# Attention scores split over two row groups, and the head norm's reciprocal root moved from ACT to Newton steps on DVE

## The diff under test

- **Scores.** The cached zeros of `qz` and POOL's copies go. A half's scores are computed with 64 partitions: half m of queries and keys where they lie (`near`), and a second copy of the same half in the other 64 partitions (`far`), so that two row groups of the array have work at once. Keys 0 to 511 go through the `near` group and keys 512 to 1023 through the `far` group, in matmuls of 256 columns by turns, then the cached keys through `near`. The context step uses `near` alone.
- **Swapped copies.** For each head POOL orders four transfers (`swap_halves`) that copy the queries' and the second half of the keys' partitions 0 to 63 to 64 to 127 and the other way round, into one of two buffers. The buffers lie in a slot of `ring` (`swap_unit`), which the weights of the experts of layer 1 get back at the end of the attention.
- **Scale.** The factor 0.125 moves from the exponential and the negated maximum into the copy of the queries (ACT, `project_odd`); the maximum is negated in the reduction.
- **Mix.** e0 is no longer scaled: the factor of e1 takes sum0/sum1 in, and the reciprocal of sum0 multiplies the product with the values when DVE copies it out.
- **Head norm.** ACT's root and DVE's reciprocal go; DVE computes the reciprocal root with a first guess on the bits (two operations) and four Newton steps (three each).

```diff
+        swap_unit = unit(None)
         outo_units = w_units(a["w_out_odd"][0], [0, 512])
...
-        qz = misc[:, 1152:1664].rearrange("p (b m t) -> p b m t", b=2, m=2)
+        swap = slot(swap_unit)[:, 0:3072].rearrange("p (b n) -> p b n", b=2)
+        kTs = [swap[:, b, 0:512] for b in range(2)]
+        qTs = [swap[:, b, 512:1536] for b in range(2)]
...
+            def swap_halves(h):
+
+                b = h % 2
+                if h >= 2:
+                    pool.wait_ge(*at("a.s", 2 * (T * (h - 2) + 8)))
+                for lo in (0, 64):
+                    to, of = slice(lo, lo + 64), slice(64 - lo, 128 - lo)
+                    ld(qTs[b][to, :], qTa[of, h, 0:LAT], f"a.sw{b}")
+                    ld(kTs[b][to, :], kTa[of, h, 512:LAT], f"a.sw{b}")
...
                     if q < 8:
-                        mm(ps[:, 3 * m, :], lhs, kTa[:, h, 0:512], start=True, stop=True)
-                        mm(ps[:, 3 * m + 1, :], lhs, kTa[:, h, 512:1024], start=True, stop=True)
-                        i = mm(ps[:, 3 * m + 2, 0:P], lhs, ckT[:, h, :], start=True, stop=True)
+                        pe.wait_ge(*at(f"a.sw{h % 2}", 64 * (h // 2 + 1)))
+                        near, far = slice(64 * m, 64 * m + 64), slice(64 - 64 * m, 128 - 64 * m)
+                        own, other = qTa[near, h, q * P:(q + 1) * P], qTs[h % 2][far, q * P:(q + 1) * P]
+                        for c in (0, 256):
+                            mm(ps[:, 3 * m, c:c + 256], own, kTa[near, h, c:c + 256],
+                               start=True, stop=True, tile_position=(64 * m, 0))
+                            mm(ps[:, 3 * m + 1, c:c + 256], other, kTs[h % 2][far, c:c + 256],
+                               start=True, stop=True, tile_position=(64 - 64 * m, 0))
+                        i = mm(ps[:, 3 * m + 2, 0:P], own, ckT[near, h, :],
+                               start=True, stop=True, tile_position=(64 * m, 0))
...
+                pe.sem_inc(s(f"slot{swap_unit % NS}_free"), 1)
...
-                        i = A(dst, ps[:, b:b + 3, 0:384], ACT.Copy)
+                        i = A(dst, ps[:, b:b + 3, 0:384], ACT.Copy, scale=0.125 if j < 8 else 1.0)
...
-                        ch(nc.vector.tensor_reduce(gstf[:, c + m:c + m + 1], bank(3 * m, 3)[:, 0:w], AX.X, ALU.max))
-                        ts(gstf[:, c + 2 + m:c + 3 + m], gstf[:, c + m:c + m + 1], -0.125, None, ALU.mult
-                           ).then_inc(s("a.nm"), 1)
+                        nc.vector.tensor_reduce(gstf[:, c + 2 + m:c + 3 + m], bank(3 * m, 3)[:, 0:w], AX.X, ALU.max,
+                                                negate=True).then_inc(s("a.nm"), 1)
...
-                    dve.wait_ge(*at("a.std", h + 1))
-                    ch(rec(gstf[:, 60:69], gstf[:, 48:57]))
+                    x, y, w = gstf[:, 48:57], gstf[:, 60:69], gstf[:, 72:81]
+                    ch(ts(y.bitcast(I32), x.bitcast(I32), 1, None, ALU.arith_shift_right))
+                    ch(ts(y.bitcast(I32), y.bitcast(I32), -1.0, float(0x5f3759df), ALU.mult, ALU.add))
+                    for _ in range(4):
+                        ch(tt(w, y, y, ALU.mult))
+                        ch(stt(w, w, -0.5, x, ALU.mult, ALU.mult))
+                        ch(stt(y, w, 1.5, y, ALU.add, ALU.mult))
...
-                    ch(tt(gstf[:, c + 7:c + 8], gstf[:, c + 7:c + 8], lamc[:, 4:5], ALU.mult))
+                    ch(stt(gstf[:, c + 7:c + 8], gstf[:, c + 4:c + 5], gstf[:, c + 7:c + 8], lamc[:, 4:5],
+                           ALU.mult, ALU.mult))
...
-                    ch(ts(e0, e0, gstf[:, c + 6:c + 7], None, ALU.mult))
...
-                    cp(o[:, q, :], ps[:, 7, 0:P]).then_inc(s("a.oev"), 1)
+                    r = (n % 4) * 8 + 6
+                    ts(o[:, q, :], ps[:, 7, 0:P], gstf[:, r:r + 1], None, ALU.mult).then_inc(s("a.oev"), 1)
```

More of the change, by code:

```diff
@@ L138, in build @@
                    "a.kt": ("r.kt", T), "a.s": ("r.stmm", 16), "a.t": ("r.sc", T), "a.pv": ("h.x", 10),
-                   "a.ckT": ("r.ktev", T), "a.tev": ("r.oev", T), "a.e": ("h.vtev", 2 * T), "a.std": ("r.std", 1),
+                   "a.ckT": ("r.ktev", T), "a.tev": ("r.oev", T), "a.e": ("h.vtev", 2 * T),
                    "a.nm": ("r.sm", T), "a.a": ("r.qf", 8), "a.oev": ("r.on", T), "a.var": ("r.var", 1)}
@@ L433, in load @@
                     sp.wait_ge(*at(f"slot{n % NS}_free", n // NS))
+                if n == swap_unit:
+                    sp.sem_inc(s(f"slot{n % NS}_landed"), 16)
+                    return
                 dst = slot(n) if len(src.shape) == 2 else slot(n).rearrange("p (k n) -> p k n", k=src.shape[1])
@@ L620, in _ @@
             ld(misc[:, 0:2048].rearrange("p (a n) -> p a n", a=2), tab["rope"], "a.rope")
[L622 to L629, removed]
+            def swap_halves(h):
[6 more added lines that the diff above has]
+                    ld(kTs[b][to, :], kTa[of, h, 512:LAT], f"a.sw{b}")
             pool.wait_ge(*at("q.rope", 16))
+            landed(pool, swap_unit)
+            swap_halves(0)
             ld(ckrow, a["cache_k"][0, 0].rearrange("t h d -> t (h d)"), "a.ck")
[L633 to L636, removed]
+            swap_halves(1)
             pool.wait_ge(*at("q.mm", 34))
@@ L644, in _ @@
             pool.wait_ge(*at("a.kctx_out", 16))
-            for n in range(2, len(steps)):
-                queries(n)
+            for h in range(2, AH):
+                swap_halves(h)
             after_mixer(1)
@@ L1137, in scores @@
                     h, q = steps[n]
-                    pe.wait_ge(*at("a.qz", n + 1))
                     if n:
                         pe.wait_ge(*at("a.e", 2 * (n - 1) + m + 1))
-                    lhs = qz[:, n % 2, m, :]
                     if q < 8:
-                        mm(ps[:, 3 * m, :], lhs, kTa[:, h, 0:512], start=True, stop=True)
-                        mm(ps[:, 3 * m + 1, :], lhs, kTa[:, h, 512:1024], start=True, stop=True)
-                        i = mm(ps[:, 3 * m + 2, 0:P], lhs, ckT[:, h, :], start=True, stop=True)
-                    else:
-                        i = mm(ps[:, 3 * m, 0:P], lhs, kTa[:, h, LAT:NT], start=True, stop=True)
+                        pe.wait_ge(*at(f"a.sw{h % 2}", 64 * (h // 2 + 1)))
[8 more added lines that the diff above has]
+                               start=True, stop=True, tile_position=(64 * m, 0))
+                    else:
+                        near = slice(64 * m, 64 * m + 64)
+                        i = mm(ps[:, 3 * m, 0:P], qTa[near, h, LAT:NT], kTa[near, h, LAT:NT],
+                               start=True, stop=True, tile_position=(64 * m, 0))
                     i.then_inc(s("a.s"), 1)
@@ L1439, in exps @@
                         c = (n % 4) * 8
-                        A(eb[:, n % 2, m, 0:w], bank(3 * m, 3)[:, 0:w], ACT.Exp, scale=0.125,
+                        A(eb[:, n % 2, m, 0:w], bank(3 * m, 3)[:, 0:w], ACT.Exp,
                           bias=gstf[:, c + 2 + m:c + 3 + m], accum_out=gstf[:, c + 4 + m:c + 5 + m]
@@ L1448, in evacuate @@
                         A(dst(512 * g, w), ps[:, 6 + g % 2, 0:w], ACT.Copy, **kw).then_inc(s("a.tev"), 1)
-                def deviations(h):
-                    act.wait_ge(*at("a.var", h + 1))
-                    A(gstf[:, 48:57], gstf[:, 48:57], ACT.Sqrt).then_inc(s("a.std"), 1)
                 exps(0)
@@ L1462, in attention @@
                     done = tev_of[n]
-                    if q == head_step - 1 and h:
-                        deviations(h - 1)
                     if n + 2 < len(steps):
@@ L1469, in attention @@
                         done = head_tev[h - 1]
-                deviations(AH - 1)
                 evacuate(lambda o, w: yTv[:, AH - 1, o:o + w], done, 9, scale=lamc[:, 6:7])
```

## The program it belongs to

```python
def diff_attention(q, k, v, lam):          # 8 heads, two halves of 64 per head
    s = jnp.einsum("bqhmd,bkhmd->bhmqk", qi, k).astype(jnp.float32) * scale   # scale = 64 ** -0.5
    p = jax.nn.softmax(s, axis=-1)
    a = p[:, :, 0] - lam * p[:, :, 1]
    return jnp.einsum("bhqk,bkhe->bqhe", a.astype(v.dtype), v)

def diff_output(o, subln_g, lam_init, w_out):
    o = rms_norm(o, subln_g) * (1.0 - lam_init)     # per head, over 128 columns
    return o.reshape(B, L, D_MODEL).astype(w_out.dtype) @ w_out
```

## Baseline

| what | value |
|---|---|
| runs | 4121.98, 4121.37, 4118.04 us; median 4121.37 us |
| profiled execution | 4115.99 us, of which the span of the program 4114.2 us |
| busy PE, DVE, ACT, POOL | 3833.4 (93%), 1758.6 (43%), 812.1 (20%), 233.0 us (6%) |
| granted TensorE clock, mean | 0.964 of full speed |
| attention of layer 1 | 2525.0 to 3077.5 us of the span |

### One profiled run, no edit

How to read it: one execution, slowest core, us unless ns; L and a number is a source line. 1 busy time by engine, 2 the same in 40 slices (tenths; PEclk the granted TensorE clock), 3 DMA queues, 4 the chain that set the end, 5 groups by cost and what they waited for, 6 DMA issues and landing times.

```text
span 4114.2 us, 52028 instructions
## 1 busy us (share of the span) xinstructions
PE 3833.4 (93%) x21616; PEld 2856.7 (69%) x21616; DVE 1758.6 (43%) x4358; ACT 812.1 (20%) x1872; POOL 233.0 (6%) x384
## 2 busy tenths in 40 slices
PE   6978999889997999999979999999989799999996
PEld 2435545644446999999965544666664599999996
DVE  5432002564425544444422313777762554444442
ACT  1103000121002111111130002555550211111112
POOL 0010000000000000000000000101010000000001
PEclk9999999999997999999989999999999799999998
DMA  8751012123313888888860111000001288888886
GB/s 320 253 199 39 21 47 81 54 103 120 148 72 110 277 282 284 288 287 287 281 222 21 41 40 43 1 1 1 1 34 77 79 277 287 287 287 283 277 277 224
DMA packets 278252, 649.12 MB, mean 158 GB/s; under 512 B 8296, under 2 KB 8673, under 8 KB 274754
## 3 DMA queue, kind: packets, MB, share of 16 engines
q1 hardware_dynamic: 245202, 517.05, 34.9%
q0 software_dynamic: 32816, 128.76, 9.9%
HBM read 588.76 MB, written 57.02 MB: 157 GB/s over the span
## 4 chain that ended last, share of the span: by engine, by line
PE 83%; DVE 7%; ACT 5%; DMA 2%; issue 2%; SPq 0%; POOL 0%; DVEq 0%; ACTq 0%; POOLq 0%
PE ps L1069 25%; PE ps L778 13%; PE ps L1095 12%; PE ps L950 6%; PE ps L781 6%; PE ps L747 3%; PE ps L885 3%; PE ps L901 3%; ACT hT L1440 2%; PE ps L1143 2%; PE ps L1144 2%; ACT hT L1254 1%; DVE gst L1974 1%; PE ps L1157 1%; DVE hT L1994 1%
## 5 line engine op out<-in xcount | busy, mean ns | idle before, releaser
L1069 PE MATMUL ps<-big,ring 128*128 128x144 f32 x8192 | 1031.7, 288 | 4.2 <-DVE big L1906 4.2
L1069 PEld LDWEIGHTS ps<-big,ring 128*128 128x128 f32 x8192 | 1014.6, 191 | 13.0 <-issue 11.6
L778 PE MATMUL ps<-hT,ring 128*128 128x384 f32 x1728 | 562.9, 490 | 7.4 <-issue 7.4
L1095 PE MATMUL ps<-big,ring 128*128 128x144 f32 x4096 | 512.0, 286 | 0.0
L1095 PEld LDWEIGHTS ps<-big,ring 128*128 128x128 f32 x4096 | 505.6, 190 | 0.0
L778 PEld LDWEIGHTS ps<-hT,ring 128*128 128x128 f32 x1728 | 331.0, 192 | 238.8 <-issue 13.0
L1934 DVE TENSOR_TENSOR big<-big,ps 128x144 f32<-128x144 f32 x256 | 77.8, 304 | 502.4 <-ACT big L1384 498.9
L1384 ACT ACTIVATE big<-ps 128x144 f32<-128x144 f32 x256 | 74.3, 290 | 980.4 <-PE ps L1069 980.4
L1974 DVE TENSOR_REDUCE gst<-ps 128x1 f32<-128x1152 f32 x144 | 177.6, 1233 | 168.6 <-PE ps L1145 168.2
L950 PE MATMUL ps<-ring,yT 128*128 128x512 f32 x576 | 247.5, 592 | 0.0
L781 PE MATMUL ps<-ring,hT 128*128 128x512 f32 x576 | 247.5, 592 | 0.0
(11 more groups left out here) (345 smaller groups left out, 3820.4 us busy)
## 6 DMA issues: line engine op xcount, KB each, us to landing
ring<-in_moe_wg SPq DMA_DIRECT2D x64, 2048.0 KB, 10.2
ring<-in_moe_wu SPq DMA_DIRECT2D x64, 2048.0 KB, 14.0
ring<-in_moe_wd SPq DMA_DIRECT2D x64, 2048.0 KB, 11.0
ring<-in_w_mod SPq DMA_DIRECT2D x24, 2048.0 KB, 12.1
big<-aff_t POOLq DMA_DIRECT2D x30, 512.0 KB, 3.9
ring<-in_w_in_even SPq DMA_DIRECT2D x7, 2048.0 KB, 7.8
ring<-in_w_in_odd SPq DMA_DIRECT2D x6, 2048.0 KB, 10.2
big<-x_res POOLq DMA_DIRECT2D x24, 512.0 KB, 7.4
```

The lines of the kernel that those rows point to most:

```text
L778: i = mm(ps[:, b + g, 0:384], w[:, k, c * P:(c + 1) * P], hTv[:, k, g * 384:(g + 1) * 384], start=k == 0, stop=k == DK - 1)
L1069: last_mm = mm(ps[:, 3 + f % 2, g * CAP:(g + 1) * CAP], w[u - n0][:, k, c * P:(c + 1) * P], xsT[b][:, k, :], start=k == 0, stop=k == DK - 1)
L1095: last_mm = mm(ps[:, 3 + d % 2, 0:CAP], w[4 + d // 4][:, k, (d % 4) * P:(d % 4 + 1) * P], hid[:, k, :], start=k == 0, stop=k == DK - 1)
```

## Timing with the edit

New time over old: 0.9843, so faster.

| | before | after |
|---|---|---|
| median of 4 runs each | 4119.7 us (4116.3 to 4121.98) | **4055.55 us** (4052.29 to 4056.05) |
| profiled execution, span | 4115.99, 4114.2 | 4052.29, 4050.5 |
| busy PE, DVE, ACT, POOL | 3833.4, 1758.6, 812.1, 233.0 | 3771.6, 1705.9, 791.1, 195.6 |
| granted clock, mean | 0.964 | 0.960 |

The ratio is 0.9843, 95% interval 0.9826 to 0.9860: 64 us faster by the medians. The forecast was 4046 in a range of 4026 to 4100.

A forecast was written before the change was run, and what follows sets the result against it. Regular attention steps were held by a DVE and ACT loop (7.02 us), PE close behind (6.90). Seven heads −66.9, head 0 −7.2, its first steps −3.0, the end +2.3: −75 from 4121.4 gives 4046 us, range 4026 to 4100.

The forecast's parts named there:

- S: PE's scores of one half in an attention step: two row groups at once, 1.30 us against 1.94.
- Turns: Rival: row groups of the scores run one after the other, PE's step 7.31 us, time 4139; chance 0.06.
- half overlap: Rival: the two row groups overlap only partly, scores of a half at 1.7 us, time 4081; chance 0.13.
- loads don't hide: Rival: weight loads don't run under passes on the same rows, scores of a half 2.0 us, time 4120; chance 0.04.
- PE's step: PE's work for one head and 128 queries in layer 1's attention: to fall from 6.90 to 5.59 us.
- T: PE's eight transposes of probabilities in an attention step: taken as unchanged at 0.87 us.
- T9: PE's ninth transpose of probabilities in an attention step: taken as unchanged at 0.11 us.
- PV: PE's product of probabilities with the values in an attention step, 18 passes: taken as unchanged at 2.01 us.
- The DVE and ACT loop: Second loop of an attention step, reciprocal to reciprocal: to fall from 7.02 to 5.85 us and hold regular steps.
- The head norm as an even trade: Norm of a finished head: ACT's 2.8 us of loads and root replaced by 3.3 us of DVE; extras stay 8.0.
- At no cost: POOL's query copies become four transfers a head, ordered some 50 us before needed, so PE would not wait.
- The clock: Rival: PE's 0.26 us holes bring a half-clock window in every attention step, step 7.29 us, time 4138; chance 0.03.

The follow-up runs named there:

- one_group: Changed kernel with all of a half's score matmuls on one row group, same count and sizes: 4158.94 us, 1.0114 of the kernel before.
- root_on_act: Changed kernel with ACT's root and DVE's reciprocal in place of the Newton steps: 4044.28 us, 0.9832 of the kernel before.
- fill: Changed kernel plus two unused 512-column matmuls in PE's wait at the context step of each head but the last: 4038.01 us, 0.9810 of before.
- newton_twice: Changed kernel with eight Newton rounds in place of four: 4079.57 us, 0.9914 of the kernel before.
- spread_fill: Changed kernel with the Newton operations and multiply spread over six steps, plus two unused matmuls in the context step's wait: 4014.15 us, 0.9754 of before.

## Review

### Why the prediction was right, and what it missed

Right in mechanism and sign, short in size: 64 us gained and not 75, the time 9.5 us above the forecast. Point by point:

- *Scores on PE*: S 1.30 foretold, 1.28 measured; both groups' first passes 0.01 apart. "Turns", "half overlap" and "loads don't hide" fell, the last by one_group's 0.215 us passes with a load each on the same rows. The rule of the Trainium skill, "TensorE: Matmul & The Clock Gate", Part 3, that a weight load overlaps matmuls only where row groups differ, would have given 4120; the measurement decides against it here. The same page of the Trainium skill, "Why this matters for your kernels", says that matmuls on distinct row groups run concurrently; the 0.01 us agrees.
- *PE's step*, 5.59 foretold, is the first mis-sized term. Its parts are 1.02 + 1.28 + 0.17 + 2.10 + 1.28 = 5.85. I counted 0.11 on the way in and out within S, but nothing for the passes outside it: T grew by 0.15, T9 by 0.06, PV by 0.09. "TensorEngine Tiling (Array Packing)" of the Trainium skill, Key Properties, says that changing the tiling mode drains TensorE, without a time. The rows here put it at 0.06 to 0.10 on either side of each change, the same in one_group. PE therefore has no 0.26 us hole; its step and the other loop come out alike.
- *The DVE and ACT loop*: 5.85 foretold and measured. Its parts were less good and cancel: reciprocal to combination 0.46 for 0.39, first maximum to first exponential 1.44 for 1.39, first exponential to second 1.21 for 1.32. It is why the regular step came out right although PE's did not; that PE's stretched step reaches 5.85 and does not pass it is luck.
- *A head*: 58.65 foretold, 59.65 on average. The context step took 4.43 and not 3.9 (+0.5). The step behind it took 7.20 in four heads and 8.70 in three, where the half clock lasted longer, against 7.3 (+0.5 on average). The norm's step was 9.29 for 9.15, the turn 7.63 for 7.85. The heads before are 68.0 on average, not 68.2, so the seven gained 58.5 and not 66.9: 8.4 of the miss.
- *Start, end, outside*: the way to head 0's context step gained 9.2 for 10.2, half of the miss because PE waited 3.31 us ahead of the third step's scores and ran them at half clock, half in the context step (4.31 where 4.06 stood, with 0.2 to be gained); the end lost 2.5 for 2.3; the rest of the program moved by +1.5. With the heads: −58.5 − 9.2 + 2.5 + 1.5 = −63.7, the difference of the two profiled executions.
- *The head norm as an even trade* (ACT's 2.8 us for DVE's 3.3) held in the step itself but not over the head. ACT's first exponential comes 2.8 us after the first load in both kernels with the root (2684.00 to 2686.81, 2670.70 to 2673.52 in root_on_act). Over a step of 5.85 that makes 2.7 us, the Newton block 3.44. So the trade costs 0.7 us a head in this step, where the prediction's terms make 0.5; and the head of root_on_act is 1.5 shorter, since it also holds less half clock (0.95 for 0.93 over the heads).
- *At no cost*: held. The transfers of swapped halves land within 3.3 to 3.5 us of their order (the medians of a stretch), over 50 us before they are needed, and PE waited for none of them.
- *The clock*: regular steps ran at 1.00, so that rival fell; but the stretches after waits of 2 to 3 us cost 0.9 to 2.9 us each, and fill shows that one goes with its wait. Not every such wait has one: in head 1 of fill PE waits 3.08 us at the norm (to 2608.15), and 2604 to 2612 us shows 1.00.

What is left open: why the half clock behind the context step lasts 6.8 us in some heads and half of that in others. In the changed kernel the two alternate by head, as the two buffers do; but in newton_twice the long one comes in heads 3 and 6 alone, so the buffer alone does not decide it.

### What to carry to other kernels

Splitting a half-height contraction over two row groups brought the scores of a half from 2.14 us on one row group to 1.28, but every change between whole array and row groups costs about 0.35 us in and out together, nearly half of it in the neighbours: count the changes, and shorten the loop through the other engines at the same time, or the gain stops at that loop. When work moves to an engine that is half idle, ask where in its order it stands: the same 14 operations and their multiply made one step 3.4 us longer in one piece, and in pieces behind each step's last use three steps some 0.4 us each (spread_fill). A wait of TensorE can have a slow stretch behind it, which belongs to its price.

### What was not expected

A change of tiling mode stretches the passes before and after it, not only the group itself (T 0.87 to 1.02, PV 2.01 to 2.10 us). Two matmuls of 512 columns whose result nobody uses made seven heads 2.13 us shorter each, 15 us together (17.5 by the medians), since PE's next step then ran at the full clock. And both single halves of the change brought only some 20 us each where together they bring 64.
